# Output-slab loads ahead of the seventh conv head, and the first two cache units one slot earlier, in a hybrid decoder step

**Profile.** One profiled execution on the slowest core, in us unless ns is written; L12 is line 12 of the kernel. 1 busy time (PEld: TensorE's weight loads), 2 busy tenths in 40 slices (PEclk: granted clock), 3 DMA queues, 4 the chain that ended last, 5 costly groups with the idle time before them and its releaser, 6 DMA issues.

```text
span 1684.7 us, 30018 instructions; the slowest of 8 cores (1669.5 to 1684.7 us)
## 1 busy us (share of the span) xinstructions
PE 1367.4 (81%) x9074; PEld 709.6 (42%) x9074; DVE 1017.2 (60%) x1611; ACT 794.3 (47%) x1570; POOL 567.1 (34%) x775
## 2 busy tenths in 40 slices
PE   3888989888885888776886967889886867899984
PEld 2444555433442444332343434444443434455543
DVE  4566876563775777543385755865467656864433
ACT  3565665342463765322354654652255454653220
POOL 5132344223232344533222432443213333353301
PEclk9999999998997999988997989999999888999997
DMA  9797998965689797667658686427849778238744
GB/s 192 141 174 139 154 159 143 176 209 160 166 172 135 126 138 138 212 215 252 212 133 158 125 159 115 101 87 258 280 153 187 134 132 150 49 107 295 241 163 163
DMA packets 76310, 278.00 MB, mean 165 GB/s; under 512 B 14186, under 2 KB 21482, under 8 KB 56938
## 3 DMA queue, kind: packets, MB, share of 16 engines
q0 software_dynamic: 29056, 187.51, 55.5%
q1 hardware_dynamic: 47098, 88.57, 15.9%
HBM read 360.76 MB, written 54.43 MB: 246 GB/s over the span
## 4 chain that ended last, share of the span: by engine, by line
PE 40%; DMA 23%; DVE 15%; issue 10%; ACT 5%; POOL 4%; SPq 1%; DVEq 1%; ACTq 0%; POOLq 0%
PE psb L106 34%; PE psb L105 5%; DMA slab<-wcat 5%; DMA s_cb<-cv 4%; DMA s_cb<-ck 4%; DVE cacc L134 4%; DMA s_h0n<-sts 3%; DMA ssm_s<-s_h0n 2%; DMA s_xin<-spx 2%; DVE t L124 2%; PE psb L109 2%; DMA xt<-xp 1%; SPq L156 1%; DVE xdt L124 1%; DVE s_cacc L134 1%
## 5 line engine op out<-in xcount | busy, mean ns | idle before, releaser
L106 PE MATMUL psb<-hT,slab 128*128 128x512 bf16 x2560 | 614.6, 392 | 34.0 <-DVE gtmp L134 11.0
L106 PEld LDWEIGHTS psb<-hT,slab 128*128 128x128 bf16 x2560 | 252.0, 101 | 327.6 <-issue 76.3
L134 DVE SCALAR_TENSOR_TENSOR cacc<-cext,cwT,cacc 128x512 f32<-128x512 f32 x288 | 245.1, 857 | 31.2 <-ACT cext L121 10.5
L124 POOL TENSOR_TENSOR xdd<-xdt,ecd 128x512 bf16<-128x512 bf16 x64 | 70.0, 1094 | 320.0 <-DVE xdt L124 266.2
L106 PE MATMUL psb<-slab,hT 128*128 128x512 bf16 x512 | 124.4, 390 | 34.7 <-DMA slab<-wcat 19.0
L134 DVE SCALAR_TENSOR_TENSOR MT<-E,CBm 128x512 bf16<-128x512 f32 x128 | 95.9, 762 | 84.4 <-ACT E L121 83.6
L121 ACT ACTIVATE gt<-psb 128x512 f32<-128x512 f32 x96 | 56.6, 596 | 152.0 <-PE psb L106 152.0
L121 ACT ACTIVATE cacc<-psb,cbT,cwT 128x512 f32<-128x512 f32 x96 | 75.0, 781 | 93.4 <-PE psb L106 87.8
L106 PE MATMUL psb<-ysT,slab 128*128 128x512 bf16 x512 | 117.9, 389 | 0.1
L124 DVE TENSOR_TENSOR s_h0n<-s_h0n,psb 128x512 f32<-128x512 f32 x64 | 43.3, 684 | 104.5 <-PE psb L106 54.0
L124 POOL TENSOR_TENSOR s_h0n<-s_h0n,s_cdg 128x512 f32<-128x512 f32 x64 | 68.3, 1074 | 78.8 <-ACT s_h0b L121 78.7
(11 more groups left out here) (312 smaller groups left out, 2533.2 us busy)
## 6 DMA issues: line engine op xcount, KB each, us to landing
slab<-wcat POOLq DMA_DIRECT2D x84, 1024.0 KB, 13.4
slab<-wb POOLq DMA_DIRECT2D x62, 1024.0 KB, 7.5
wb<-wcat POOLq DMA_DIRECT2D x16, 1024.0 KB, 18.8
s_h0n<-sts SPq DMA_DIRECT2D x64, 256.0 KB, 5.8
ssm_s<-s_h0n SPq DMA_DIRECT2D x64, 256.0 KB, 6.5
xt<-xp SPq DMA_DIRECT2D x22, 512.0 KB, 7.5
s_cb<-ck POOLq DMA_DIRECT2D x16, 512.0 KB, 9.2
s_cb<-cv POOLq DMA_DIRECT2D x16, 512.0 KB, 8.9
```

Source lines behind the costliest of these rows:

```text
L106: return self.e.matmul(out, lhsT=lhsT, rhs=rhs, start=start, stop=stop)
L124: return Dry() if self.e is None else self.e.tensor_tensor(out=out, in0=in0, in1=in1, op=op)
L134: return Dry() if self.e is None else self.e.scalar_tensor_tensor(out=out, in0=in0, scalar=scalar, in1=in1, op0=op0, op1=op1)
```

**Starting point.**

| | before |
|---|---|
| time, median of 3 runs | 1716.04 us (1696.66 to 1731.66) |
| time of the profiled execution | 1686.24 us |
| its span, slowest core | 1684.7 us (cores 1669.5 to 1684.7) |
| mean granted TensorE clock, by core | 0.931 to 0.937 |
| TensorE matmul / VectorE / ScalarE / GpSimd busy | 81% / 60% / 47% / 34% |
| DMA moved, mean | 278.00 MB, 165 GB/s |
| chain that ended last: TensorE / DMA / VectorE / issue | 40% / 23% / 15% / 10% |

**Task.**

```python
def _mem_attention(q, k, v):                  # sample group: k, v come from the caches
    s = jnp.einsum('blhd,bmhd->bhlm', qh, k).astype(jnp.float32) * (ATT_HEAD_DIM ** -0.5)
    p = jax.nn.softmax(s, axis=-1).astype(v.dtype)
    return jnp.einsum('bhlm,bmhd->blhd', p, v).reshape(b, L, ATT_WIDTH)

def _layer(...):
    xbc_c = jax.nn.silu(_causal_dwconv(conv_ext, conv_w, conv_b))
    ...
    y_att = _mem_attention(q, mem_k, mem_v) * jax.nn.silu(z_att)
    ...
    x_out = x + merged @ w_out
```

**Change tried.** In the seams of tiles 1 to 3 the loads behind O0 and O1 (these are QU0 and X1) are issued ahead of the seventh conv head (n = 6) instead of after the loop; the last seam keeps them after it. In tiles 2 and 3 the load of cache unit 0 is the first thing in GpSimd's seam, and that of unit 1 follows the seventh conv head. TensorE uses unit 0 in the seam after its sixth conv chunk, unit 1 at the end of slot 0, none at the end of slot 1, and units 2 to 7 in slots 2 to 7 as before. The load of unit 2 is issued in slot 1.

```diff
@@ pe_seam (act_seam and dve_seam alike, with act_cache and dve_cache) @@
                 if n == 3 and t == 0:
                     pe_ride(e, "BC0")
+                if n == 5 and 2 <= t:
+                    pe_cache(e, t, -1)
@@ pool_seam @@
         new, old = t < 4, t > 0
+        if new and t >= 2:
+            pool_cache(e, t, 0)
         if new and old:
             sample_done(e, t - 1)
         for n in range(8 if new else 6):
             if new:
+                if old and n == 6:
+                    for cb in range(2):
+                        next_slab(e, "O%d" % cb, t - 1)
                 pool_chead(e, t, n)
+                if t >= 2 and n == 6:
+                    pool_cache(e, t, 1)
...
-        if old:
+        if old and not new:
             for cb in range(2):
                 next_slab(e, "O%d" % cb, t - 1)
         if not new:
             return
         next_slab(e, "X0", t)
         next_slab(e, "ZS0", t)
-        if t >= 2:
-            pool_cache(e, t, 0)
...
+    CACHE_AT = {-1: 0, 0: 1, 2: 2, 3: 3, 4: 4, 5: 5, 6: 6, 7: 7}
+
     def pe_cache(e, t, s):
-        if s < 8 and t == 2:
-            pe_sK(e, s)
-        if s < 8 and t == 3:
-            pe_sV(e, s)
+        if s in CACHE_AT and t == 2:
+            pe_sK(e, CACHE_AT[s])
+        if s in CACHE_AT and t == 3:
+            pe_sV(e, CACHE_AT[s])
@@ pool_slot @@
-        if t >= 2 and 1 <= s < 8:
-            pool_cache(e, t, s)
+        if t >= 2 and s in (1, 3, 4, 5, 6, 7):
+            pool_cache(e, t, max(2, s))
```

More of the change, by code:

```diff
@@ L1336, in act_seam @@
                         act_norm(e, "mem", j)
+                if n == 5 and 2 <= t:
+                    act_cache(e, t, -1)
                 if n in (6, 7) and t == 0:
@@ L1376, in dve_seam @@
                         dve_mean(e, "mem", j)
+                if n == 5 and 2 <= t:
+                    dve_cache(e, t, -1)
                 if n in (4, 5) and t == 0:
@@ L1426, in pool_seam @@
         pool_xdd(e, t, 0)
+    CACHE_AT = {-1: 0, 0: 1, 2: 2, 3: 3, 4: 4, 5: 5, 6: 6, 7: 7}
     def pe_cache(e, t, s):
-        if s < 8 and t == 2:
-            pe_sK(e, s)
-        if s < 8 and t == 3:
-            pe_sV(e, s)
+        if s in CACHE_AT and t == 2:
+            pe_sK(e, CACHE_AT[s])
+        if s in CACHE_AT and t == 3:
+            pe_sV(e, CACHE_AT[s])
     def act_cache(e, t, s):
-        if s < 8 and t == 2:
-            act_sK(e, s)
+        if s in CACHE_AT and t == 2:
+            act_sK(e, CACHE_AT[s])
     def dve_cache(e, t, s):
-        if s < 8 and t == 3:
-            dve_sV(e, s)
+        if s in CACHE_AT and t == 3:
+            dve_sV(e, CACHE_AT[s])
     def pe_slot(e, t, g, j):
```

**Forecast.** The prediction took TensorE's waits for the first cache unit of a seam as the limit. 23.5 + 4 - 4 - 3 gave about 20 us off 1716 us, shaded down to 1693 us, range 1664 to 1714.

**Effect.** Run time went down by 1.1%.

| | before | changed |
|---|---|---|
| time, median | 1706.35 us (4 runs, 1691.75 to 1731.66) | 1675.09 us (4 runs, 1673.43 to 1677.38) |
| ratio of the times, 95% interval | | 0.9886 (0.9861 to 0.9912) |
| span of the slowest core, profiled | 1684.7 us | 1675.8 us |
| DMA share in the chain that ended last | 23% | 20% |

The account below looks back on a forecast made before the run.

Parts of the forecast that it names:

- Two waits of 23.5 us in all go: TensorE's waits for the first cache unit in the third and fourth token tiles, 11.6 + 11.9 us, both disappear.
- 4 us more from matmuls that no longer run slowly after the gap: TensorE's matmuls just after each wait, 0.43 us against 0.22 later, speed up: some 2 us a gap, 4 together.
- Unit 1, loaded ahead of the last slabs, lands some 5 us before its use: Used at the end of slot 0: 3 MB should land in about 21 us, some 5 us before the use at 911.
- Up to 1 us a seam for the cache unit: Cost of the cache unit entering a TensorE-bound stretch of the seam: up to 1 us each.
- 1 us a seam for slab issues ahead of the conv head: Cost in the seam: slab issues, three of which took 1.63 us, delay the seventh conv head by 1 us.
- 3 us taken back in later slots: VectorE and the later DMA waits of units 4 and 7 take back perhaps 3 us of the gain.
- The way to the other side: Seam cache load collides with slabs; TensorE waits 10 us or more for each; 1752 us; slower by over 2%: chance 0.03.

**Why the prediction was right, and where it missed.**

The kernel became 1.1% faster (ratio 0.9886, 0.9861 to 0.9912; 1675.09 us). The main cause is that the load of cache unit 0 (the first of the eight parts in which the key or value cache comes, in tiles 2 and 3) is issued at the start of the seam, the stretch that opens a tile, instead of behind the slab loads at its end. TensorE waited for it 11.6 us in tile 2 and 11.9 us in tile 3, at the end of slot 0, with nothing else to do. With only this load moved in the kernel before, the time fell to 0.9860 of it (0.9806 to 0.9914), as far as with the whole change; with only the slab loads moved it fell to 0.9962 (0.9938 to 0.9985).

- **Two waits of 23.5 us in all go: right.** They went in every kernel with the early load. Over the eight cores the medians of the two waits were 12.4 and 12.3 us, 24.7 in all; the forecast had the slowest core's. The waits in slots 4 and 7 were said to stay, and stayed: 26.5 and 25.5 us of waiting in all became 12.0 and 12.9.
- **4 us more from matmuls that no longer run slowly after the gap: right.** Slot 0 to slot 1 fell from 27.1 and 26.9 us to 12.5 us, 29.0 us together, 4.3 us more than the median waits; the part of the slot behind the wait became 4.0 us shorter in the two tiles.
- **Unit 1, loaded ahead of the last slabs, lands some 5 us before its use: right in kind, the margin smaller.** The changed kernel never waited for it, but in tile 2 it landed only 0.9 to 4.0 us early. In the variant with VectorE's operation sooner three cores waited for it, by 1.3 us at most. Loaded in slot 1, it cost up to 3.5 us of waiting with the slabs early, and 2.3 to 5.6 us with the slabs in their old place.
- **Up to 1 us a seam for the cache unit: wrong for tile 3, and the term that was mis-sized.** The seam of tile 2 grew by 1.3 us, that of tile 3 by 7.1 us (50.4 to 57.5). The prediction counted the unit's matmuls and not the PSUM bank that they occupy, one of a ring of three. In tile 2 ScalarE empties it within 1 us. In tile 3 VectorE does, 8 us after the unit's last matmul and behind several other operations, and the seventh conv chunk waited 4.8 us for the bank on all eight cores. The sixteen matmuls behind that wait ran at a granted clock of 0.70 and took 1.7 us longer, the same effect that the forecast counted as a gain elsewhere. On one core TensorE also waited 5.0 us for the unit's probabilities. With the units used in their old slots the seam was 50.8 us again, and the ratio 0.9827 (0.9793 to 0.9861). With VectorE's operation alone put one conv chunk sooner the seam was still 56.8 us, since the gate values and the probabilities came too late for that.
- **1 us a seam for slab issues ahead of the conv head: right in kind, and for tile 1 in size.** With the slab loads alone moved the seams grew by 1.1, 0.1 and 0.5 us in tiles 1, 2 and 3, with a new wait of 0.9 us behind the conv chunks in tiles 1 and 2. The sum counted the cost for two seams; there are three.
- **3 us taken back in later slots: right in size, not in place.** Slots 1 to 3 grew by 1.4 us in tile 2 and 1.9 us in tile 3, and slots 3 to 7 hardly at all.
- **Not foreseen: a shorter slab wait in tile 1**, where no cache unit runs. TensorE's longest wait for a slab fell from 16.3 to 12.9 us with the slab loads alone moved. Net of the longer seam, tile 1 gained 0.9 us from seam to slot 3 in the changed kernel and nothing with the slab part alone.
- **The way to the other side**, a collision of the early load with the slabs of the seam, did not happen: unit 0 landed 6.0 to 13.9 us before its use on every core. The danger was not empty, though: with the slab loads left behind that of unit 1, TensorE waited up to 4.1 us for a slab at the end of tile 2's seam.

The sum was 20 us and the measured gain about 19 (15 to 24 by the interval), partly by luck. The seams of tiles 2 and 3 cost 8.4 us where 4 were forecast, and slot 0 gave 1.5 us more than its two terms. The stretches themselves show 17 us, 3 less than the sum; where the other 2 us lie they do not show. The likeliest time, 1693 us, missed by 18 us for another reason: it started from 1716 us, the median of three runs of the kernel before. In a later set of 15 runs that kernel's median was 1698 us.

**What to carry to other kernels.**

Here a load issued behind four slab loads on one queue landed behind all four, 29 us after its issue. When the buffer of such a load has been free for long, move the issue to the point where it becomes free, and look first at that one line. Moving the use as well is a second change with its own bill: here it took a PSUM bank, and its inputs and the engine that empties the bank were not as early as the matmul. Price a moved piece of work by who frees what it occupies, not only by its busy time.

**What the runs showed of the hardware.**

The large loads that GpSimd issued in these seams landed in the order of their issue. In tile 2 of the kernel before, on the slowest core, four slabs of 1 MB and the two halves of unit 0 were issued between 887.1 and 892.7 us. The slabs landed at 898.9, 905.6, 912.0 and 916.8 us, the halves at 919.2 and 922.1. Issued at 855.5 us in the changed kernel, with two slabs just ahead, the same two halves landed at 870.6 and 873.0.

Loads of 128 KB took anything from 2.4 to 11.3 us from issue to landing in these two kernels. These are the four that bring the gate values, issued by SyncE in tile 3's seam. On the slowest core they look as if the change had slowed them, before and then changed:

```profile
DMA to landing us min/median/max: 2.5/3.3/6.8
```

```profile
DMA to landing us min/median/max: 10.0/10.3/10.3
```

Over all eight cores they do not: the medians of the cores run from 3.3 to 10.0 us before and from 3.4 to 10.3 us in the changed kernel. The Trainium skill, "DMA: Bandwidth & Descriptors", section "Issuing engines are not separate DMA queues", says that transfers started by different engines run on the same 16 DMA engines and interleave. By that, an early load on GpSimd's queue could delay SyncE's. These landing times show no such shift; what they show is a scatter of some 8 us, which a consumer placed right behind such a load has to expect. No run varied the neighbouring traffic alone.
